# Loading three blocks of the first expert's weights during the last product of the stage before

### What does this kernel compute?

```python
x = x + memory_cross_attention(rmsnorm_2(x, g_mem_q[l]), rmsnorm_2(mem, g_mem_kv[l]), ...)   # ends with o @ w_o
x = x + moe_ffn(rmsnorm_2(x, g_ffn[l]), w_router[l], b_router[l], w_expert_in[l], ...)
...
def expert_block(args):              # one block of rows of one expert
    e, tok, g = args
    xb = hf[tok]
    gu = xb @ w1[e] + b1[e]          # 1024 x 2048
    gate = jnp.minimum(gu[:, :D_FF], SWIGLU_LIMIT)
    up = jnp.clip(gu[:, D_FF:], -SWIGLU_LIMIT, SWIGLU_LIMIT)
    act = (up + 1.0) * gate * jax.nn.sigmoid(SWIGLU_ALPHA * gate)
    return (act @ w2[e] + b2[e]) * g[:, None]     # 1024 x 1024
```

### What does the change do?

Three of the first expert's loads are issued from the middle stage, behind the load of the second unit of the last product in the second pass, and left out of the expert stage's program. The last four units of the middle stage go to buffers 3, 2, 3, 2 instead of 3, 1, 0, 2, since buffers 0 and 1 lie in the first ring slot. In the expert stage, the wait for the first gathered rows moves from block 5 to block 7 (counted from 0). The semaphores of the ring are made earlier.

```diff
-        buf_of = [j % 2 if j < FIRST_PASS else (2, 3, 1, 0)[(j - FIRST_PASS) % 4] for j in range(len(unit_order))]
+        buf_of = [j % 2 if j < FIRST_PASS else (2, 3, 1, 0)[(j - FIRST_PASS) % 4] for j in range(len(unit_order) - 4)] + [3, 2, 3, 2]
...
+        w_loaded = [sem(f"w_loaded{i}") for i in range(9)]
+        AHEAD_W = 3
...
+                if unit == ("mo", 1, 1):
+                    for i in range(AHEAD_W):
+                        sp.dma_start(wring[i], t["expert_w"][i, :, :]).then_inc(w_loaded[i], 16)
                 if unit == ("mq", 1, 3):
...
-        w_loaded = [sem(f"w_loaded{i}") for i in range(9)]
...
                     for c in range(6):
                         i = 6 * s + c
+                        if i < AHEAD_W:
+                            continue
                         if i == 5:
                             sp.wait_ge(pool_done, po["midc"])
+                        if i == 7:
                             sp.wait_ge(rows_in, 16)
                         if i == 8:
                             sp.wait_ge(pe_done, pe["slots2"])
```

### What does the profiler show before the change?

One profiled execution on the slowest core, in us unless ns is written; L12 is line 12 of the kernel. 1 busy time (PEld: TensorE's weight loads), 2 busy tenths in 40 slices (PEclk: granted clock), 3 DMA queues, 4 the chain that ended last, 5 costly groups with the idle time before them and its releaser, 6 DMA issues. The chain is left out here.

```text
span 3159.1 us, 33335 instructions
## 1 busy us (share of the span) xinstructions
PE 2549.0 (81%) x12787; PEld 1192.6 (38%) x12787; DVE 1382.4 (44%) x3088; ACT 690.8 (22%) x1946; POOL 713.5 (23%) x632
## 2 busy tenths in 40 slices
PE   8997885675556858766788987869999999899994
PEld 4454332341111414322345766733333333333331
DVE  3945666667778686566544143151111111111113
ACT  1212322322223232353223152110101000000001
POOL 0202343334444434544431010200000000000002
PEclk9998997897777989778999998979999999999997
DMA  5229999999999999999996472189999999999996
GB/s 191 104 72 368 400 377 370 389 400 421 420 416 415 416 401 411 381 407 415 421 421 265 140 233 70 54 347 414 410 414 404 415 413 411 405 420 411 406 414 261
DMA packets 152577, 1099.44 MB, mean 348 GB/s; under 512 B 17792, under 2 KB 24448, under 8 KB 54656
## 3 DMA queue, kind: packets, MB, share of 16 engines
q0 software_dynamic: 79232, 556.31, 43.6%
q1 hardware_dynamic: 64896, 529.97, 42.2%
q10 hardware_dynamic: 8288, 11.02, 1.0%
HBM read 1065.77 MB, written 31.46 MB: 347 GB/s over the span
## 5 line engine op out<-in xcount | busy, mean ns | idle before, releaser
L1996 PE MATMUL banks<-arena,spare 128*64 128x512 f32 x2048 | 645.5, 765 | 429.3 <-ACT spare L1937 422.1
L1867 DVE SCALAR_TENSOR_TENSOR arena<-arena 128x1024 f32<-128x1024 f32 x512 | 626.3, 1227 | 443.0 <-DMA arena<-in_expert_uv,picked 442.0
L1758 POOL DMA_INDIRECT arena<-in_expert_uv,picked x512 | 584.4, 1141 | 921.5 <-PE banks L1996 713.5
L2249 PE MATMUL banks<-arena,aT 128*64 128x512 f32 (+1 forms) x4032 | 613.5, 504 | 26.2 <-DMA arena<-in_expert_w 25.5
L1996 PEld LDWEIGHTS banks<-arena,spare 128*64 128x64 f32 x2048 | 149.3, 162 | 840.9 <-ACT spare L1937 599.3
L2249 PEld LDWEIGHTS banks<-arena,aT 128*64 128x64 f32 (+1 forms) x4032 | 213.7, 125 | 400.4 <-issue 356.9
L2573 DVE TENSOR_SCALAR aT<-banks 128x512 f32<-128x512 f32 (+1 forms) x49 | 30.2, 616 | 627.0 <-PE banks L2267 627.0
L2261 PE MATMUL banks<-arena,aT 128*64 128x512 f32 (+1 forms) x2016 | 303.9, 501 | 0.4
L2189 POOL DMA_INDIRECT picked<-moe_rows,extra x32 | 30.5, 954 | 1016.8 <-PE banks L2235 933.7
L1926 ACT ACTIVATE spare<-spare 128x2 f32<-128x2 f32 x256 | 52.0, 203 | 901.0 <-DVE arena L1867 900.9
L1154 PE MATMUL banks<-aT,arena 128*128 128x256 f32 x768 | 181.5, 395 | 1.7 <-DVE aT L1119 1.7
(11 more groups left out here) (316 smaller groups left out, 2099.7 us busy)
## 6 DMA issues: line engine op xcount, KB each, us to landing
arena<-in_expert_w SPq DMA_DIRECT2D x192, 2048.0 KB, 36.3
arena<-in_mid_w SPq DMA_DIRECT2D x58, 1024.0 KB, 9.0
arena<-in_w_q SPq DMA_DIRECT2D x8, 2048.0 KB, 13.2
expert_rows<-aT ACTq DMA_DIRECT2D x70, 128.0 KB, 9.0
arena<-in_expert_uv,picked POOLq DMA_INDIRECT x512, 12.4
expert_rows<-h SPq DMA_DIRECT2D x8, 1024.0 KB, 14.8
arena<-in_w_in SPq DMA_DIRECT2D x3, 2048.0 KB, 13.8
arena<-in_w_out SPq DMA_DIRECT2D x2, 2048.0 KB, 7.8
```

The costliest lines, as they stand in the source:

```text
L1758: eng.indirect_dma_start(places[place_of[n]], None, uv_rows, bass.IndirectOffsetOnAxis(ap=eidx[:, n:n + 1], axis=0))\
L1867: nc.vector.scalar_tensor_tensor(out=u, in0=u, scalar=1.0, in1=twice[tt % 2][:, n % 2, :], op0=ALU.mult, op1=ALU.mult, accum_out=dots[:, k ...
L1996: mm = nc.tensor.matmul(bank[g * HALF:(g + 1) * HALF, sum_bank[tt] + half, :], diag[:, (n + g) % NDIAG, :], places[place_of[n + g]][:, D + ...
L2249: mm = nc.tensor.matmul(bank[tile, b_, 0:width], xT[:, c % 2 * 4 + k, r0:r0 + nrows], w[:, k * D + lo:k * D + lo + width], start=c % 2 == ...
```

### What were the times without the change?

| | |
|---|---|
| time, median of 3 | 3154.69 us |
| profiled execution, its own time | 3160.97 us |
| profiled span | 3159.1 us |
| TensorE busy | 2549.0 us (81%) |
| VectorE busy | 1382.4 us (44%) |
| ScalarE busy | 690.8 us (22%) |
| GpSimd busy | 713.5 us (23%) |
| HBM read, written | 1065.77 MB, 31.46 MB |
| loads of the expert weights | 192 of 2048 KB, median 36.3 us from issue to landing |
| the last 8 loads of 1 MB units of the middle stage | median 4.8 us from issue to landing |

### What happened to the run time?

Run time stayed within half a per cent, down by 0.17%.

The changed kernel takes 3149.73 us (median of 15 runs, 3144.27 to 3154.52), the kernel before 3154.82 us beside it (15 runs, 3149.10 to 3162.90). The ratio is 0.9983, with a 95% interval of 0.9976 to 0.9990: faster by 5.4 us, with 3.2 to 7.6 us as the interval. The forecast was 2.5 us.

A forecast was written before the change was run, and what follows sets the result against it. In the expert stage the DMA runs at full share and TensorE is almost always busy, so the end moves with both starts. 3 less 0.5 gives about 2.5 us saved: 3152.2 us, range 3147.5 to 3155.2 us.

The forecast's parts named there:

- The early bytes are moved into idle time at almost no cost: Middle stage: 6.3 MB, about 15 us, go where the DMA share is 0.10; buffer waits of the last two units cost 0 to 1 us.
- Four blocks: Expert stage entry: four blocks from 2061 us are through at about 2082 us, so the rows arrive near 2088.6 us, 3 us sooner.
- only block 7: Expert stage, before block 8: only block 7 is left to load there, where blocks 5 to 7 nearly filled the stretch before.
- The DMA will idle ahead of block 8: Expert stage: block 8, with 9 and 10, waits for blocks 0 and 1 and slots2, so the DMA idles some 10 us.
- The lead is lost: Expert stage entry: the DMA stands idle some 10 us before block 8, so the 15 us moved early are not expected back.
- What stays is the earlier gather: Expert stage entry: rows come 3 us sooner, and TensorE, slots2, block 8 and the end move by as much.
- The rival: Expert stage: early bytes shorten the DMA-bound stage as the slots2 wait ends sooner; some 11 us saved, 3144 us; faster given 0.14.

### Why the time was forecast right and the reason was not

The measured gain is 5.4 us (ratio 0.9983, 0.9976 to 0.9990), within the 0.2% that was forecast. The forecast was 2.5 us, with a range that held the time. That it held is partly luck: it left out a gain of 4.9 us and counted one of 3 us that does not reach the end by itself. The weights come in blocks of 2 MB, six for each expert and loaded in order; the stage is counted from the store of the normed rows, which ends the middle stage, to the first gather of the last stage. Point by point:

- **The early bytes are moved into idle time at almost no cost: right.** The last product of the stage before took 27.86 us with the change and without it, though the loads of two of its units have to wait for their buffers. The 0 to 1 us charged for that was not needed.
- **"Four blocks" lie ahead of the gather of the first expert's rows and "only block 7" behind it: this count was wrong.** Block 6 is the first of the second expert, and its load waits for that expert's number, 22.6 us in the trace of the changed kernel, until 2081.1 us. So three blocks were issued ahead of the gather and two behind it, and this wait, not the one for the rows (1.3 us more), made an idle stretch of the DMA that the forecast does not have: shares 0.66 and 0.60 in two stretches of 10 us, 7.4 us idle, against 2.0 us in the 10 us of the kernel before in which its loads wait for the rows.
- **The DMA will idle ahead of block 8, since that block and all behind it wait for slots2, a result that TensorE computes after blocks 0 and 1: right.** The DMA share was 0.79 and 0.58 in two stretches of 10 us there, 6.3 us idle. The forecast said some 10 us, with one block to load ahead of that wait instead of two. In all the idle time in the first 60 us from the first weight load of the stage on grew from 4.1 to 14.5 us.
- **"The lead is lost": this step failed.** It is not lost whole. 6.29 MB at 411 GB/s are 15.3 us, the idle time grew by 10.4 us, and 4.9 us are left. That is the gain: the stage is 4.0 us shorter in the trace, the kernel 5.4 us faster by the times.
- **"What stays is the earlier gather", and TensorE, slots2, block 8 and the end all move by as much: this step failed too.** The gather did land sooner, in 5.0 instead of 9.3 us: 4.3 us sooner, where the forecast had 3. But with the wait for the rows put ahead of block 4 and nothing loaded early, TensorE got its rows just as soon, 30.8 us after the store, and the stage was 2.3 us longer than before, the kernel's ratio 0.9995 (0.9985 to 1.0005). A sooner start of TensorE is not by itself what the end follows. In the changed kernel it can help in another way: it brings slots2 forward, which ends the DMA's second idle stretch.
- **The rival, some 11 us if the slots2 wait ends sooner: its mechanism was right, its condition was not met.** With the slots2 products put one block sooner, the second idle stretch closed, and the kernel was 9.5 us faster than before (ratio 0.9970, 0.9959 to 0.9982).

The main cause of the outcome is the DMA's account in the first 60 us of the expert stage: the bytes loaded early, less what its new idle time costs. Early bytes included, the DMA is ahead of the kernel before by 4.4 us of transfer in the changed kernel, and by 11.9 us with slots2 one block sooner; by 5.5 us with the early blocks and the wait for the rows left at block 5; it stands at -0.4 us with that wait ahead of block 4 and nothing early, and at -0.6 us with it moved to block 7 and nothing early. The stages were shorter by 4.0, 11.6 and 8.0 us in the first three and longer by 2.3 and 0.5 us in the others. No stage is off from its lead by more than 2.5 us. The starts of TensorE do not order the stages so: 30.9, 29.1 and 28.9 us after the store in the first three, 30.8 and 37.2 us in the others, and 35.1 us before. From there on the DMA's share is 1.00 or 1.01 in every stretch up to 3080 us in all six traces, so its lead at that point is kept.

What a gather costs beside the weights also came out. It took 5.0 us from issue to TensorE with an idle DMA, 9.3 us with five blocks issued ahead of it, and 11.4 us when the weights ran on without a pause. In this last case, with the wait for the rows at block 7 and nothing early, six blocks (12.6 MB) were issued ahead of the gather. When the rows reached TensorE the DMA had moved about 12.7 MB since the first of them (345, 437 and 390 GB/s for 10 us each, and 2.5 us at 397), the rows' own 0.4 MB among it, so the rows did not have to wait until the sixth block was through. Between 2078 and 2082 us of that trace the packets of the weights' queue took 81.1% of the DMA engines' time and those of the gather's queue 23.4%, so both were served in the same stretch. The Trainium skill, page "DMA: Bandwidth & Descriptors", section "Queues, rings and completion order", says that each DMA engine alternates between the queues it has work for, a packet at a time; the trace agrees, by these two shares.

How the last few us divide is left open: the profile of one run moves by about that much, as the 2.3 us with nearly the same number of bytes shows.

### What carries over to other kernels?

In a stage that the DMA paces, take the time of the bytes that were loaded early and subtract the idle time that the DMA gains from the first load on: that difference, and not the start of TensorE, was the gain of the prefetch here. A prefetch only moves the idle time if the next wait in the issuing program ends when it ended before, so go through the loads that are left, one by one, and look for the wait that each meets. Here there were two: one for the second expert's number, one for slots2. Moving the small slots2 product by one block brought 4.1 us by the ratios, beside the 5.4 us of the prefetch. The first wait still leaves the DMA idle for 5.9 us in that faster kernel (shares 0.66 and 0.75); no run here removes it. Measure such a gain from a mark next to the change, as the work ahead of it drifted by more than the gain here.

### What was not expected of the hardware?

The first is the drift ahead of the change. The kernel before and the two that only move the wait for the rows and load nothing early run the same instructions up to the store of the normed rows, and yet it began at 2056.49, 2051.81 and 2047.19 us in their profiles. That is a spread of 9.3 us, nearly twice the 5.4 us of the change. The second is the clock at the router. Its first 64 products took 1.95 or 1.96 us in two of the profiles, at a granted clock of 1.00 of full speed (2.4 GHz), and 3.58 to 3.60 us in the other four, at 0.50 (1.2 GHz); in those two the router was done 1.8 us sooner after the store.
